# A position bias added by TensorE for even heads and multiplied in by VectorE for odd ones

**Profile.** One profiled execution on the slowest core, in us unless ns is written; L12 is line 12 of the kernel. 1 busy time (PEld: TensorE's weight loads), 2 busy tenths in 40 slices (PEclk: granted clock), 3 DMA queues, 4 the chain that ended last, 5 costly groups with the idle time before them and its releaser, 6 DMA issues. The chain is left out here.

```text
span 1466.1 us, 22912 instructions; the slowest of 8 cores (1451.9 to 1466.1 us)
## 1 busy us (share of the span) xinstructions
PE 1133.3 (77%) x6768; PEld 536.0 (37%) x6768; DVE 791.1 (54%) x1406; ACT 684.9 (47%) x1157; POOL 450.6 (31%) x570
## 2 busy tenths in 40 slices
PE   0449977942557799889429999999971689999996
PEld 0224433411324444334204444445430234444443
DVE  1887868311653488785102333323330468888875
ACT  1414333401424411885115666666655356666654
POOL 6122312218977511110202323333303012222221
PEclk9979988975889999999759999999995799999998
DMA  9555785679992355455375857786518944544431
GB/s 161 74 72 79 135 154 87 123 145 132 161 176 49 72 120 115 102 121 143 124 114 96 188 106 185 131 171 130 112 36 215 232 128 148 153 161 149 139 116 72
DMA packets 186939, 187.93 MB, mean 128 GB/s; under 512 B 74537, under 2 KB 166569, under 8 KB 184770
## 3 DMA queue, kind: packets, MB, share of 16 engines
q1 hardware_dynamic: 145202, 145.94, 41.3%
q0 software_dynamic: 41616, 40.52, 20.0%
HBM read 165.33 MB, written 60.51 MB: 154 GB/s over the span
## 5 line engine op out<-in xcount | busy, mean ns | idle before, releaser
L1173 ACT ACTIVATE sb_PT<-ps 128x512 bf16<-128x512 f32 (+3 forms) x256 | 138.1, 541 | 133.2 <-PE ps L1242 127.8
L358 PE MATMUL ps<-sb_xt,sb_wu 128*128 128x512 bf16 x768 | 172.3, 384 | 24.2 <-DVE sb_wu L406 20.9
L801 PE MATMUL ps<-sb_xn,sb_wq 128*128 128x512 bf16 (+1 forms) x800 | 179.2, 380 | 8.4 <-DVE sb_sg L930 4.4
L614 POOL TENSOR_TENSOR sb_MMr<-sb_II,sb_sc 128x896 bf16<-128x896 bf16 x64 | 109.2, 1708 | 236.4 <-PE ps L1284 236.4
L261 POOL DMA_DIRECT2D sb_xt<-xT x128 | 68.2, 600 | 187.2 <-PE ps L358 184.3
L1583 PE MATMUL ps<-sb_wgate,sb_h1T 128*128 128x512 bf16 x512 | 119.2, 387 | 7.2 <-DMA sb_wgate<-w_gate 5.9
L1235 PE MATMUL ps<-sb_BT,sb_KT 64*128 64x384 bf16 (+5 forms) x288 | 97.7, 343 | 34.3 <-DMA sb_tab<-g_d 33.8
L1583 PE MATMUL ps<-sb_wout,sb_msT 128*128 128x512 bf16 x512 | 118.7, 386 | 5.0 <-DMA sb_wout<-w_out 3.2
L358 PEld LDWEIGHTS ps<-sb_xt,sb_wu 128*128 128x128 bf16 x768 | 75.8, 99 | 119.7 <-issue 32.9
L614 POOL TENSOR_TENSOR sb_MM<-sb_II,sb_sc 128x896 bf16<-128x896 bf16 x64 | 108.6, 1761 | 24.2 <-PE ps L837 24.2
L801 PEld LDWEIGHTS ps<-sb_xn,sb_wq 128*128 128x128 bf16 x800 | 76.3, 99 | 101.8 <-issue 21.2
(11 more groups left out here) (170 smaller groups left out, 2138.3 us busy)
## 6 DMA issues: line engine op xcount, KB each, us to landing
sb_xt<-xT POOLq DMA_DIRECT2D x128, 128.0 KB, 7.2
sb_xr<-x_own SPq DMA_DIRECT2D x32, 512.0 KB, 5.2
out<-sb_et SPq DMA_DIRECT2D x32, 512.0 KB, 2.7
sb_TZ<-kk_d SPq DMA_DIRECT2D x128, 120.0 KB, 4.4
u_d<-sb_ut SPq DMA_DIRECT2D x16, 512.0 KB, 8.6
sb_U<-u_d SPq DMA_DIRECT2D x64, 128.0 KB, 11.9
sb_xn<-xTn POOLq DMA_DIRECT2D x64, 128.0 KB, 5.9
v_d<-sb_sv SPq DMA_DIRECT2D x34, 192.0 KB, 2.0
```

The costliest lines, as they stand in the source:

```text
L358: ins = q.matmul(B.f32(k), lhsT=wu[:, kt, c0 + ct * 128:c0 + (ct + 1) * 128], rhs=x[:, kt, :], start=(kt == 0), stop=(kt == 7))
L614: return q.tensor_tensor(out=MM[:].rearrange("p k (w c) -> p k w c", w=2), in0=II[:].rearrange("p (w c) -> p w c", w=2).unsqueeze(1).broad ...
L801: ins = q.matmul(B.f32(f)[:, 0:w], lhsT=wq[:, kt, w0 + i * 128:w0 + (i + 1) * 128], rhs=x[:, kt, 0:w], start=(kt == 0), stop=(kt == 7))
L1173: B.emptied(k, q.activation(out=PT[f % 8][0:F.K, 0:F.n], in_=B.f32(k)[0:F.K, 0:F.n], func=AF.Exp))
```

**Starting point.**

| | before |
|---|---|
| median of 3 runs | 1466.95 us |
| the profiled execution | 1467.77 us (span of its slowest core 1466.1 us) |
| mean granted TensorE clock of the cores | 0.904 to 0.914 |
| TensorE busy over the span | 1133.3 us (77%) |
| VectorE, ScalarE, GpSimd busy | 791.1, 684.9, 450.6 us |
| u's stage, 50 to 310 us: TensorE's waits for VectorE's products | 31.8 us in 4 waits |
| 900 to 950 us (attention): TensorE / VectorE / ScalarE / GpSimd busy | 48.23 / 16.83 / 32.05 / 16.46 us of 50 |
| granted clock there | 1.00 |

**Reference program.**

```python
proj = rms_norm(h, norm_pre) @ w_in
u_s, z_s, q, k, v, z_n = jnp.split(proj, splits, axis=-1)
y_s = s5_bidirectional(u_s, ...)
...
# tokens on a 128 x 64 grid, 8 heads of 64, window 8 rows x 16 columns
scores = jnp.einsum('brqhd,brikhd->bhrqik', q, k_blk) * scale + bias   # bias from na_rpb
scores = jnp.where(col_in[:, None, :], scores, finfo.min)
probs = jax.nn.softmax(scores, axis=(-2, -1))
out = jnp.einsum('bhrqik,brikhd->brqhd', probs, v_blk)
```

**Patch.** For odd heads the table holds the exponential of the bias, taken once by ScalarE in the states stage, and VectorE multiplies it into the probabilities; TensorE keeps the added bias for even heads. The tile order of u's stage moves by one tile, with the order of two VectorE steps and one load; GpSimd builds the matrices of two groups ahead of its wait in the states stage.

```diff
-        ORDER = [t for i in range(8) for t in (i, 8 + i)]
+        ORDER = [0] + [t for i in range(7) for t in (1 + i, 8 + i)] + [15]
...
-                if n == 0:
+                if n == 1:
                     for kt in range(8):
                         d_wz.start(q.dma_start(out=wu[:, kt, 512:1024], in_=wsrc[:, kt, 512:1024]))
...
                 if n == 1:
+                    factor_tables(1, 0)
+                if n == 2:
                     scale_weights(d_wz, 512)
-                if n == 2:
-                    factor_tables(1, 0)
...
# phase_states, GpSimd: builds of groups 0 and 1 first
+            build(e, q, 0)
+            build(e, q, 1)
             d_U[0].wait(e, 15)
...
-                for d in range(2):
-                    b = 2 * g + d
-                    if b >= 4:
-                        a = b - 4
-                        B.wait_full(e, ("Z", a // 2 * 3 + 1 + a % 2))
-                    build_powers(q, MM[b % 4], II, sc, d * 32 + g).then_inc(s_mm, 1)
+                if g >= 2:
+                    build(e, q, g)
...
# phase_states, SyncE and ScalarE
                 if g == 12:
                     d_gt.wait(e, 0)
+                    e.wait_ge(s_gt, 1)
                     d_g.start(q.dma_start(out=dr["g_d"], in_=gt[:]))
...
             for g in range(33):
+                if g == 5:
+                    d_gt.wait(e, 0)
+                    q.activation(out=gt[64:128], in_=gt[64:128], func=AF.Exp).then_inc(s_gt, 1)
...
# phase_attend
-        tab8 = many("tab8", 4, [128, 4, 256], BF16)
+        tab8 = many("tab8", 4, [64, 4, 256], BF16)
...
-                q.memset(tab7[i][0:64], -30000.0).then_inc(s_zero, 1)
+                q.memset(tab7[i][0:64], (-30000.0, 0.0)[i % 2]).then_inc(s_zero, 1)
...
             if p >= 2:
                 B.wait_full(e, ("s", 64 * (p - 1) - 1))
+                e.wait_ge(s_prob, 32 * (p - 1))
...
-            src = gdv[16 * (2 * p + h):16 * (2 * p + h) + 16]
+            src = gdv[64 * h + 16 * p:64 * h + 16 * p + 16]
...
# scores
-                               ..., start=True, stop=False)
-                own = identM[:] if F.K == 128 else identM[lo, lo]
-                bias = bias_of(F, (a, at, blk, nblk))
-                for rows, t in bias:
-                    ins = q.matmul(out[:, rows], lhsT=own, rhs=t, start=False, stop=(t is bias[-1][1]))
+                               ..., start=True, stop=(F.e == 1))
+                if F.e == 0:
+                    bias = bias_of(F, (a, at, blk, nblk))
+                    for rows, t in bias:
+                        ins = q.matmul(out[:, rows], lhsT=identM[0:F.K, 0:F.K], rhs=t, start=False, stop=(t is bias[-1][1]))
...
# values
-            B.wait_read(e, ("s", f))
+            if F.e == 0:
+                B.wait_read(e, ("s", f))
+            else:
+                e.wait_ge(s_prob, prob_count[f])
...
# VectorE of phase_attend
             for f in range(NF + LAG + 3):
+                if f < NF and fills[f].e == 1:
+                    biased(e, q, f)
                 if f < NF and f % 8 in (2, 4):
...
+        def biased(e, q, f):
+            F = fills[f]
+            e.wait_ge(d_tab[F.p % 2].sem, 16 * N_TAB * (F.p // 2 + 1))
+            B.wait_read(e, ("s", f))
+            for a, at, blk, nblk in F.parts:
+                w = STRIPW[a]
+                pt = PT[f % 8][0:F.K, at:at + nblk * 8 * w].rearrange("p (r c) -> p r c", c=w)
+                for rows, t in bias_of(F, (a, at, blk, nblk)):
+                    ins = q.tensor_tensor(out=pt[:, rows], in0=pt[:, rows], in1=t, op=ALU.mult)
+            ins.then_inc(s_prob, 1)
...
# bias_rows, host: heads sorted, even ones first
-    tab = np.where(valid[None], vals, np.float32(-30000.0))
+    tab = np.where(valid[None], vals, np.float32(-30000.0))[[0, 2, 4, 6, 1, 3, 5, 7]]
```

More of the change, by code:

```diff
@@ L648, in phase_states @@
         d_sv = [c.loads("sv%d" % i) for i in range(3)]
-        s_mm, s_state, s_hist, s_one, s_wq, s_silu = [c.sem("m_" + n) for n in ("mm", "state", "hist", "one", "wq", "silu")]
+        s_mm, s_state, s_hist, s_one, s_wq, s_silu, s_gt = [c.sem("m_" + n) for n in ("mm", "state", "hist", "one", "wq", "silu", "gt")]
         udv = dr["u_d"].rearrange("(g h) j hf c -> j h g hf c", h=16)
@@ L717, in pool_prog, with build @@
                     load_tile(e, q, 2)
-                for d in range(2):
-                    b = 2 * g + d
-                    if b >= 4:
-                        a = b - 4
-                        B.wait_full(e, ("Z", a // 2 * 3 + 1 + a % 2))
-                    build_powers(q, MM[b % 4], II, sc, d * 32 + g).then_inc(s_mm, 1)
+                if g >= 2:
+                    build(e, q, g)
             for T in range(3, 9):
                 load_tile(e, q, T)
+        def build(e, q, g):
+            for d in range(2):
+                b = 2 * g + d
+                if b >= 4:
+                    a = b - 4
+                    B.wait_full(e, ("Z", a // 2 * 3 + 1 + a % 2))
+                build_powers(q, MM[b % 4], II, sc, d * 32 + g).then_inc(s_mm, 1)
         def sp_prog(q):
@@ L1030, in phase_attend @@
         d_y = c.loads("y")
-        s_mm, s_zero, s_pv, s_rec, s_wt = [c.sem("n_" + n) for n in ("mm", "zero", "pv", "rec", "wt")]
+        s_mm, s_zero, s_prob, s_pv, s_rec, s_wt = [c.sem("n_" + n) for n in ("mm", "zero", "prob", "pv", "rec", "wt")]
         ydv = dr["y_d"].rearrange("(g h) j c -> j h g c", h=16)
@@ L1043, in phase_attend @@
         pv_count = [sum(F.b <= 7 or not F.last for F in fills[:f + 1]) for f in range(NF)]
+        prob_count = [sum(F.e for F in fills[:f + 1]) for f in range(NF)]
         n_acc = 0
@@ L1135, in load_tab @@
                 else:
-                    ps = slice(64 * h + 16 * kr, 64 * h + 16 * kr + 16)
                     d.start(q.dma_start(out=tab8[i][ps, :, 0:128], in_=src[:, :, 32 * (7 - kr):32 * (11 - kr)]))
@@ L1221, in bias_of @@
                 return ((slice(0, 12), inner[:, 0:12]), (slice(12, 16), t7))
-            return ((slice(0, 8), t8[64 * F.e:64 * F.e + 64]),)
+            return ((slice(0, 8), t8),)
         def scores(e, q, f):
@@ L1234, in scores @@
                 out = B.f32(k)[0:F.K, at:at + n].rearrange("p (r c) -> p r c", c=STRIPW[a])
-                q.matmul(out,
-                               lhsT=KT[F.p % 2][lo, k0:k0 + F.K],
+                ins = q.matmul(out, lhsT=KT[F.p % 2][lo, k0:k0 + F.K],
                                rhs=QT[F.p % 2][lo].rearrange("p (r c) -> p r c", c=64)[
-                                   :, 8 * blk:8 * (blk + nblk), STRIP0[a]:STRIP0[a] + STRIPW[a]], start=True, stop=False)
-                own = identM[:] if F.K == 128 else identM[lo, lo]
-                bias = bias_of(F, (a, at, blk, nblk))
-                for rows, t in bias:
-                    ins = q.matmul(out[:, rows], lhsT=own, rhs=t, start=False, stop=(t is bias[-1][1]))
+                                   :, 8 * blk:8 * (blk + nblk), STRIP0[a]:STRIP0[a] + STRIPW[a]], start=True, stop=(F.e == 1))
+                if F.e == 0:
+                    bias = bias_of(F, (a, at, blk, nblk))
+                    for rows, t in bias:
+                        ins = q.matmul(out[:, rows], lhsT=identM[0:F.K, 0:F.K], rhs=t, start=False, stop=(t is bias[-1][1]))
             B.filled(k, ins)
```

**Effect.** New time over old: 1.081, so slower.

The kernel took 1586.97 us after the change against 1466.95 us before (medians of 7 runs each): a ratio of 1.081 (95% interval 1.079 to 1.0835). In some executions of either kernel the cores of one die show a lower granted clock and the time is longer (1670.24 us in one of the seven after); the ratios leave those out. The profiled execution took 1587.06 us, its slowest core 1585.5 us. The extra time sits at two places. Attention, counted from the first score matmul to the last, took 339.8 to 341.3 us on the eight cores before and 442.8 to 446.7 us after. And it began later: on the slowest cores at 761.6 us instead of 747.0 us. From the last score on the two kernels are alike (377.9 and 377.7 us). On the slowest cores that is 105.0 + 14.6 - 0.2 = 119.4 us, the whole difference of the two spans.

A forecast was written before the change was run, and what follows sets the result against it. The prediction took TensorE to bound attention. From 1467 us it took off 50 for bias matmuls and added 6 for GpSimd and 4 for the states stage: 1427 us, range 1405 to 1452.

The forecast's parts named there:

- 50 us of bias matmuls leave the path: Attention: odd heads' bias matmuls, 44.8 us in the main group plus about 6 us narrow pieces, leave TensorE's path.
- 6 us for GpSimd: Attention: charge for new multiplies on VectorE that may wait for a 1.71 us GpSimd table build.
- 4 us for the states stage: States stage: early builds' gain against ScalarE's stop at group 5 for the bias table and its exponential; net +4 us.
- ScalarE waited for TensorE: Attention: ScalarE's exponentials idle 133.2 us, 127.8 us behind bias matmuls that never waited themselves; so TensorE is the bound.
- values run three fills behind and hide the multiplies: Attention: values run three fills behind scores, about 3.5 us, which should hide exponential plus multiply.
- eight scalings in 10.05 us: States stage before: eight bfloat16 scalings took 10.05 us beside twelve GpSimd builds; a sign the new multiplies may wait likewise.
- the way to the other side: Attention: odd-head values wait out whole GpSimd builds, 109 us against 50 saved, ending near 1530 us; slower given 0.06.
- the first wait of 13.95 us: States stage: two early builds take away this wait, but about 7 us of it should stay behind load issues.
- u's stage ended for TensorE where it had: u's stage: VectorE's work is kept and only its order swapped, so 0 us.

**Why the prediction was wrong.**

The main cause: TensorE was not held in attention by its matmuls alone. It passes three results of every group (an SSM output and two rotations) through one PSUM bank, and VectorE and ScalarE must empty that bank in between. The change sped TensorE up to the point where the bank is not yet free, and put the multiplies ahead of one of the evictions in VectorE's queue. TensorE stood for 55.6 + 20.1 us instead of 10.4 us, and in 30 of the 32 groups of eight fills (a fill is one bank of scores) the matmuls behind these waits ran at the lower clock level, so that the granted clock was 0.78 on the mean over attention instead of 0.96. With all heads' bias added by TensorE again, no multiplies and the rest kept, attention took 341 to 344 us as before. With zeros multiplied in the longer wait it took 390 us instead of 445, so about 55 us of the loss are clock; the other 50 us are waiting, less what the removed matmuls save: with the zeros a group took 11.6 us at full clock, before the change 10.1 us.

**The forecast that 50 us of bias matmuls leave the path failed twice.** Without those 50 us what remains of its sum, 6 us for GpSimd and 4 us for the states stage, is a slower kernel already; the rest of the loss lies in two things that it put at nothing, the eviction behind the multiplies and the clock (below). First the saving failed in its size: it was half of the listed durations, and these overlap. A score matmul, its bias and the first values matmul, between the first and the second rotation of a group, in the kernel before:

```profile
908.89 0.19 PE L1284 MATMUL ps<-sb_ST,sb_identM 128*128 128x64 bf16 x1 [0.39 <-ACT sb_U L1179]
...
909.22 0.39 PE L1235 MATMUL ps<-sb_BT,sb_KT 64*128 64x512 bf16 x1
909.54 0.39 PE L1242 MATMUL ps<-sb_tabI,sb_identM 128*128 128x512 bf16 x1
909.77 0.33 PE L1258 MATMUL ps<-sb_PT,sb_V 128*128 128x192 bf16 x2
...
911.13 0.36 PE L1284 MATMUL ps<-sb_ST,sb_MMr 128*128 128x64 bf16 x7
```

and with the bias gone (multiplies left out):

```profile
905.51 0.19 PE L1296 MATMUL ps<-sb_ST,sb_identM 128*128 128x64 bf16 x1 [0.77 <-ACT sb_U L1192]
...
905.84 0.39 PE L1248 MATMUL ps<-sb_BT,sb_KT 64*128 64x512 bf16 x1
906.16 0.34 PE L1270 MATMUL ps<-sb_PT,sb_V 128*128 128x192 bf16 x2
...
907.75 0.36 PE L1296 MATMUL ps<-sb_ST,sb_MMr 128*128 128x64 bf16 x7 [0.50 <-DVE sb_sx L1346]
```

The values start 0.55 us behind the score with the bias and 0.32 us without it. The matmul is listed with 0.39 us and costs 0.23 us. For the 384-column form it is 0.17 us. Estimated from these two over 160 pieces, narrow ones scaled by their columns, that is about 25 us in all; with the evictions of the bank moved to the other engine, and TensorE's old wait for it gone too, attention was 17 to 28 us shorter. The Trainium skill (TensorE: Matmul & The Clock Gate, Back-to-back issue gap) gives about 216 ns for an isolated matmul of 512 columns (columns over 2.4 GHz plus 2.5 ns) and 131 ns for one in a sustained stream. The 0.23 us here are near the first figure and not the second.

Second in its place: those 25 us were not on a path that ends the stage. With the multiplies left out and the clock held up by zeros, attention took 339.2 to 340.1 us against 339.8 to 341.3 us before. In 28 of the 32 groups the four fills of odd heads are scored just ahead of the second rotation, the stretch that the evictions of the bank close. From the first rotation to the second it is 2.24 us with the bias (908.89 to 911.13 us) and 2.24 us without it (905.51 to 907.75 us), where a wait of 0.50 us takes the place of what was removed. A sign of it was in the trace ahead of the change: the wait of TensorE's first rotation for ScalarE, 10.4 us in 28 pieces, was the one wait that recurred in nearly every group, and it names the bank. The forecast read instead that ScalarE waited for TensorE and took that for proof that TensorE alone is the bound.

**That values run three fills behind and hide the multiplies was right, and beside the point.** In the changed kernel no value waited for a multiply. The one who waited was the second rotation, 55.6 us in all, for an eviction that is behind the multiplies in VectorE's program; the forecast put this at nothing. The forecast looked at who uses the multiply's result and not at what else is in VectorE's queue behind it. Only when the first rotation was evicted by ScalarE did values wait for multiplies, 19.2 us, and attention still took 401 to 408 us.

**GpSimd's builds in front of the multiplies, charged with 6 us, were about that size.** Multiplies took 0.419 us on the mean, 0.359 us median and up to 1.209 us; as an estimate, 128 times the difference of mean and median is 8 us. The row that the forecast took this from, eight scalings in 10.05 us beside GpSimd's builds, is one scaling of 8.21 us that ended with the builds, and seven of 0.34 us behind it. The slowed multiplies are part of the queue that made the bank late.

**The clock was not in the forecast at all,** neither in the sum nor as the way to the other side. It is about half of what attention lost. The Trainium skill tells of it (TensorE: Matmul & The Clock Gate, A second HAM failure mode: psum-queue depth-cycling): a kernel that cycled through PSUM banks with frequent short idle pieces between its matmul groups went back and forth between the two clock levels. This trace agrees, with 0.78 where TensorE waits 1.8 us and 0.7 us in each group and 0.96 where zeros are multiplied in the longer of these waits.

**The way to the other side was forecast at 1530 us,** by values that wait out whole GpSimd builds. That is 63 us of the 120 us that came, and by another mechanism, since no value waited.

**The states stage was forecast at +4 us, and from its first matmul to attention's first score it grew by 7.8 us:** right in the sign, too low by half. The early builds took the first wait of 13.95 us away, and ScalarE's wait for the bias table, 13.46 us, with 3.83 us of exponential stands against it; that these make up the 7.8 us is argued and not shown. **u's stage ended for TensorE where it had** (last projection at 307.2 us instead of 307.8 us), as forecast; but at the barrier behind it SyncE waited 8.1 us for TensorE's queue instead of 0.2 to 0.3 us, in every kernel that has the new order, and the states stage's first matmul came 6.8 us later (343.3 instead of 336.5 us). The cause of that wait is open. No transfer of instructions falls into it: on the slowest core one starts at 302.0 us and the next at 334.2 us, while SyncE waits from 313.7 to 321.8 us.

**What to carry to other kernels.**

Before counting removed matmuls as time won, find the recurring wait of TensorE, however small: it can name the resource that will bind next, here one PSUM bank that two other engines empty. And price the matmuls by the spacing of their starts and not by their listed durations. Work given to an engine that is one third busy is not free if something that TensorE needs stands behind it in that engine's program; look at the order, not at the share. And a TensorE that waits a little in every group can lose as much by its clock as by the waits, or more, so look at the granted clock of the stretch before explaining the rest.

**What the runs showed of the hardware that was not expected.**

Matmuls of zeros by zeros hold the clock up. 157 of them in two short waits per group took attention, in the kernel without multiplies, from 360 to 375 us down to 340 us, and 192 of them took it from 445 to 390 us in the changed kernel, although TensorE had more to do. The granted clock over attention rose with them from 0.87 to 0.96 and from 0.78 to 0.96. In each pair one run is from the chip where the kernel before took 1477.55 us and the other from one where it took 1465.49 or 1466.95 us.

Waits of well under a microsecond went with a lower clock, though not in every group. With the multiplies left out, TensorE's two waits were 0.72 us and 0.49 us per group of 10 to 13 us, and the granted clock over attention was 0.87, between 0.80 and 1.00 in stretches of 50 us; in 13 of the 32 groups the 448-column matmuls started 0.37 us apart, in the other 19, with like waits, 0.19 us; the kernel before, with one wait of 0.37 us per group, had 0.96, and 1.00 from 800 to 1050 us. The cores also spread wider without zeros: 360 to 375 us, against 339.2 to 340.1 us with them.
